# Queries, probabilities and attention sums stored by residue modulo 16

**Trace summary.** One profiled execution on the slowest core, in us unless ns is written; L12 is line 12 of the kernel. 1 busy time (PEld: TensorE's weight loads), 2 busy tenths in 40 slices (PEclk: granted clock), 3 DMA queues, 4 the chain that ended last, 5 costly groups with the idle time before them and its releaser, 6 DMA issues.

```text
span 1160.0 us, 19351 instructions; the slowest of 8 cores (1122.8 to 1160.0 us)
## 1 busy us (share of the span) xinstructions
PE 1025.8 (88%) x6247; PEld 553.1 (48%) x6320; DVE 525.9 (45%) x909; ACT 453.8 (39%) x791; POOL 235.9 (20%) x248
## 2 busy tenths in 40 slices
PE   1679998999997899999999979887878899979996
PEld 1344444554543343344664445654555666634442
DVE  2565214556663450267316754552524545523333
ACT  2353223444443222444222235653644665621111
POOL 1133102222343460133004410211212121100000
PEclk9989998999998888888899979988988999999998
DMA  9987023576664379500983924999989997524431
GB/s 216 208 192 153 35 95 88 142 168 162 168 191 107 90 127 204 121 1 1 165 137 49 123 37 80 142 131 124 149 107 145 175 160 127 95 107 154 163 135 64
DMA packets 167840, 146.12 MB, mean 126 GB/s; under 512 B 88112, under 2 KB 150832, under 8 KB 162320
## 3 DMA queue, kind: packets, MB, share of 16 engines
q0 software_dynamic: 73936, 55.67, 35.2%
q1 hardware_dynamic: 84528, 75.51, 26.4%
q10 hardware_dynamic: 9280, 13.70, 3.4%
HBM read 165.44 MB, written 34.93 MB: 173 GB/s over the span
## 4 chain that ended last, share of the span: by engine, by line
PE 72%; DMA 12%; issue 6%; ACT 4%; DVE 4%; ACTq 1%; POOL 1%; SPq 0%; DVEq 0%; POOLq 0%
PE ps L637 38%; PE ps L769 11%; DMA arena<-kscr 6%; PE ps L713 6%; DMA arena<-w_in 5%; PE ps L635 5%; PE ps L683 4%; PE ps L700 3%; PE ps L647 1%; PE ps L621 1%; DMA v_own<-arena 1%; ACT arena L869 1%; PE ps L742 1%; ACT arena L899 1%; PE ps L739 0%
## 5 line engine op out<-in xcount | busy, mean ns | idle before, releaser
L637 PE MATMUL ps<-arena 128*128 128x512 bf16 (+1 forms) x2122 | 511.3, 398 | 25.8 <-DMA arena<-w_in 10.7
L637 PEld LDWEIGHTS ps<-arena 128*128 128x128 bf16 (+1 forms) x2176 | 215.2, 101 | 288.0 <-issue 112.5
L1176 POOL TENSOR_TENSOR arena<-arena 128x512 f32<-128x512 f32 (+1 forms) x68 | 100.8, 1483 | 298.3 <-ACT arena L811 296.5
L713 PE MATMUL ps<-arena 128*128 128x344 bf16 (+1 forms) x768 | 152.5, 329 | 4.4 <-issue 1.6
L869 ACT ACTIVATE arena<-ps 128x512 bf16<-128x512 f32 x160 | 93.9, 592 | 109.1 <-PE ps L683 103.0
L769 PE MATMUL ps<-arena 128*128 128x512 bf16 (+1 forms) x565 | 125.2, 382 | 5.9 <-DVE arena L1110 5.4
L1060 DVE TENSOR_TENSOR arena<-arena 128x512 bf16<-128x512 bf16 x160 | 67.5, 424 | 121.1 <-ACT arena L869 120.4
L960 DVE TENSOR_TENSOR arena<-arena 128x256 f32<-128x256 f32 (+1 forms) x68 | 65.6, 965 | 124.7 <-ACT arena L811 124.4
L713 PEld LDWEIGHTS ps<-arena 128*128 128x128 bf16 x768 | 77.6, 104 | 55.3 <-issue 13.3
L683 PE MATMUL ps<-arena 128*128 128x128 bf16 (+2 forms) x288 | 97.2, 423 | 6.3 <-DVE arena L1032 3.7
L798 ACT ACTIVATE arena<-ps 128x512 bf16<-128x512 bf16 (+1 forms) x68 | 39.0, 574 | 155.7 <-PE ps L647 155.7
(11 more groups left out here) (109 smaller groups left out, 907.3 us busy)
## 6 DMA issues: line engine op xcount, KB each, us to landing
arena<-w_in POOLq DMA_DIRECT2D x10, 2048.0 KB, 24.1
arena<-x_halo SPq DMA_DIRECT2D x16, 1024.0 KB, 9.5
arena<-x_own SPq DMA_DIRECT2D x16, 1024.0 KB, 7.6
vscr<-arena ACTq DMA_DIRECT2D x48, 192.0 KB, 6.5
kscr<-ck POOLq DMA_DIRECT2D x8, 1024.0 KB, 32.2
arena<-w_in POOLq DMA_DIRECT2D x8, 1024.0 KB, 15.3
arena<-cv POOLq DMA_DIRECT2D x32, 256.0 KB, 7.2
y_own<-arena SPq DMA_DIRECT2D x8, 1024.0 KB, 4.0
```

What stands on the lines that cost most here:

```text
L637: ins = E.matmul(out=nbank(k)[0:nt, :], lhsT=xnT[:, j, t0:t0 + nt], rhs=W[:, j, :], start=(j == 0), stop=(j == 15))
L713: ins = E.matmul(out=gbank(g), lhsT=WG[w % 3][:, j, cs:cs + 128], rhs=xnT[:, j, t0:t0 + nt], start=(j == 0), stop=(j == 15))
L1176: E.tensor_tensor(out=rt_.rearrange("p (h f) -> p h f", h=8)[0:nt], in0=raw_.rearrange("p (h f) -> p h f", h=8)[0:nt], in1=C, op=ALU.mult) ...
```

**Starting point.**

| | before |
|---|---|
| median of the timed runs | 1155.25 us (1153.46 to 1157.43) |
| span of the profiled execution, slowest core | 1160.0 us |
| spans of all cores | 1122.8 to 1160.0 us |
| PE busy | 1025.8 us (88%) |
| DVE / ACT / POOL busy | 525.9 / 453.8 / 235.9 us |
| L683, score matmuls, 288 recorded | 97.2 us busy |
| L700, value matmuls, 736 recorded | 88.0 us busy |
| L713, gate matmuls, 768 recorded | 152.5 us busy |

**Computes.**

```python
DILATIONS = ((128, 1), (512, 4), (2048, 16))
for window, d in DILATIONS:          # positions of one residue modulo d, in blocks of 128
    s = jnp.einsum('brnqhk,brnshk->brnhqs', qb, kcat) * scale
    mask = band & has_prev           # keys at distances 0, d, 2d, .., window
    p, lse = _softmax_lse(s, mask)
    o = jnp.einsum('brnhqs,brnshk->brnqhk', p, vcat)
return _combine(outs, lses)
```

**Patch.** Positions t = 16 i + r are stored in the order of parity of r, residue r, number i. The copies into QZ bring the queries into that order, the mask tables are permuted on the host, the scores come out of TensorE in that order, so PTf holds the probabilities in it, and XY keeps the sums in it; the final product (FM) writes them back in order of position. Keys and values are read as before. Every moving operand is then read in runs of 64, 32, 16 or 8 elements. The number of matmuls and their columns are unchanged.

```diff
@@ -571,36 +571,58 @@
             kind, c, t0, nt = GTILES[g]
             return GPIECES.index((kind, c // 2 * 2)), 128 * (c % 2)
 
+        def by_residue(a):
+
+            return a.rearrange("p (i r z) -> p z r i", r=8, z=2)
+
+        def keys(hp, k0, step):
+            return KT[:, hp, sl(k0, 128, step)]
+
+        def queries(hp, r, i0, n):
+
+            v = QZ[hp % 2].rearrange("p e (r i) -> p e r i", r=16)
+            return v[:, :, r, i0:i0 + n]
+
+        def places(e, r, i0, n):
+            return XY[:, e].rearrange("p (r i) -> p r i", r=16)[:, r, i0:i0 + n]
+
+        def rq(r):
+
+            return 8 * (r % 2) + r // 2
+
         def unit_scores(u):
+
+            hp, i = u // 20, u % 20
+            every = slice(0, 16)
+            if i < 4:
+                return [(keys(hp, 4 * i + s, 16), queries(hp, slice(rq(4 * i + s), rq(4 * i + s) + 1), 0, 64), 128 * s, 64) for s in range(4)]
+            if i == 4:
+                return [(keys(hp, 1920, 1), queries(hp, every, 0, 8), 0, 128), (keys(hp, 2944, 1), queries(hp, every, 56, 8), 256, 128)]
+            if i < 12:
+                m = i - 5
+                return [(keys(hp, 2048 + 128 * m, 1), queries(hp, every, 8 * m, 16), 0, 256)]
+            r = i % 4
+            four = sl(rq(r), 4, 2)
+            if i < 16:
+                return [(keys(hp, 2048 + r, 4), queries(hp, four, 0, 64), 0, 256)]
+            return [(keys(hp, 2560 + r, 4), queries(hp, four, 32, 32), 0, 128), (keys(hp, 1536 + r, 4), queries(hp, four, 0, 32), 256, 128)]
+
+        def unit_values(u, e):
 
             i = u % 20
             if i < 4:
-                return [(sl(4 * i + s, 128, 16), sl(4 * i + s, 64, 16), 128 * s, 64) for s in range(4)]
+                return [(4 * i + s, slice(128 * s + 64 * e, 128 * s + 64 * e + 64), places(e, slice(rq(4 * i + s), rq(4 * i + s) + 1), 0, 64)) for s in range(4)]
+            half = [slice(0, 8), slice(8, 16)]
             if i == 4:
-                return [(slice(1920, 2048), slice(0, 128), 0, 128), (slice(2944, 3072), slice(896, 1024), 256, 128)]
+                return [(v, slice(c + 128 * e + 64 * par, c + 128 * e + 64 * par + 64), places(e, half[par], i0, 8)) for (v, c, i0) in ((16, 0, 0), (24, 256, 56)) for par in range(2)]
             if i < 12:
                 m = i - 5
-                return [(slice(2048 + 128 * m, 2176 + 128 * m), slice(128 * m, 128 * m + 256), 0, 256)]
+                return [(17 + m, slice(256 * e + 128 * par, 256 * e + 128 * par + 128), places(e, half[par], 8 * m, 16)) for par in range(2)]
             r = i % 4
+            four = sl(rq(r), 4, 2)
             if i < 16:
-                return [(sl(2048 + r, 128, 4), sl(r, 256, 4), 0, 256)]
-            return [(sl(2560 + r, 128, 4), sl(512 + r, 128, 4), 0, 128), (sl(1536 + r, 128, 4), sl(r, 128, 4), 256, 128)]
-
-        def unit_values(u, e):
-
-            i = u % 20
-            if i < 4:
-                return [(4 * i + s, slice(128 * s + 64 * e, 128 * s + 64 * e + 64), sl((s % 2) * 512 + (4 * i + s) // 2, 64, 8)) for s in range(4)]
-            if i == 4:
-                return [(v, sl(c + 128 * e + par, 64, 2), slice(512 * par + o, 512 * par + o + 64)) for (v, c, o) in ((16, 0, 0), (24, 256, 448)) for par in range(2)]
-            if i < 12:
-                m = i - 5
-                return [(17 + m, sl(256 * e + par, 128, 2), slice(512 * par + 64 * m, 512 * par + 64 * m + 128)) for par in range(2)]
-            r = i % 4
-            c = (r % 2) * 512 + r // 2
-            if i < 16:
-                return [(29 + r, slice(256 * e, 256 * e + 256), sl(c, 256, 2))]
-            return [(33 + r, slice(128 * e, 128 * e + 128), sl(c + 256, 128, 2)), (25 + r, slice(256 + 128 * e, 384 + 128 * e), sl(c, 128, 2))]
+                return [(29 + r, slice(256 * e, 256 * e + 256), places(e, four, 0, 64))]
+            return [(33 + r, slice(128 * e, 128 * e + 128), places(e, four, 32, 32)), (25 + r, slice(256 + 128 * e, 384 + 128 * e), places(e, four, 0, 32))]
 
         def unit_mask(u):
             i = u % 20
@@ -679,8 +701,8 @@
                     n = SLOT_OF['QK', u]
                     if n >= 2:
                         E.wait_ge(s_exp, n - 1)
-                    for kt, qs, c, nq in unit_scores(u):
-                        ins = E.matmul(out=ps_unit(u)[:, c:c + 2 * nq].rearrange("p (e q) -> p e q", e=2), lhsT=KT[:, hp, kt], rhs=QZ[hp % 2][:, :, qs], start=True, stop=True)
+                    for ks, qs, c, nq in unit_scores(u):
+                        ins = E.matmul(out=ps_unit(u)[:, c:c + 2 * nq].rearrange("p (e r i) -> p e r i", e=2, i=qs.shape[3]), lhsT=ks, rhs=qs, start=True, stop=True)
                     ins.then_inc(s_qk, 1)
                 elif ev[0] == 'PV':
                     u = ev[1]
@@ -696,8 +718,8 @@
                         E.wait_ge(s_vin[2], 48 * (hp + 1))
                     E.wait_ge(s_pt, u + 1)
                     for e in range(2):
-                        for n, (vt, pc, oc) in enumerate(unit_values(u, e)):
-                            ins = E.matmul(out=XY[:, e, oc], lhsT=Vt[:, vt, 64 * e:64 * e + 128], rhs=PTf[u % 3][:, pc], start=(u % 20 == 0 and n < 2), stop=False, skip_group_check=True)
+                        for n, (vt, pc, to) in enumerate(unit_values(u, e)):
+                            ins = E.matmul(out=to, lhsT=Vt[:, vt, 64 * e:64 * e + 128], rhs=PTf[u % 3][:, pc].rearrange("p (r i) -> p r i", i=to.shape[2]), start=(u % 20 == 0 and n < 2), stop=False, skip_group_check=True)
                     ins.then_inc(s_pv, 1)
                 elif ev[0] == 'G':
                     g, j0, j1 = ev[1], ev[2], ev[3]
@@ -1029,7 +1051,7 @@
             E.memset(QZ[0][64:128, 0], 0.0).then_inc(s_qz, 1)
             E.memset(QZ[0][0:64, 1], 0.0).then_inc(s_qz, 1)
             for h in range(2):
-                E.tensor_copy(out=QZ[0][64 * h:64 * h + 64, h], in_=QTA[64 * h:64 * h + 64, 0, 0:1024]).then_inc(s_qzc, 1)
+                E.tensor_copy(out=QZ[0][64 * h:64 * h + 64, h].rearrange("p (z r i) -> p z r i", z=2, r=8), in_=by_residue(QTA[64 * h:64 * h + 64, 0, 0:1024])).then_inc(s_qzc, 1)
             E.memset(KTsP.rearrange("p h t -> p (h t)"), 0.0).then_inc(s_qs, 1)
             E.wait_ge(s_qs, 2)
             for b in range(4):
@@ -1047,7 +1069,7 @@
                     else:
                         E.wait_ge(s_qk, SLOT_OF['QK', 20 * hp - 21] + 1)
                     for e in range(2):
-                        E.tensor_copy(out=QZ[hp % 2][64 * e:64 * e + 64, e], in_=QTA[64 * e:64 * e + 64, hp, 0:1024]).then_inc(s_qzc, 1)
+                        E.tensor_copy(out=QZ[hp % 2][64 * e:64 * e + 64, e].rearrange("p (z r i) -> p z r i", z=2, r=8), in_=by_residue(QTA[64 * e:64 * e + 64, hp, 0:1024])).then_inc(s_qzc, 1)
                 elif ev[0] == 'XC':
                     hp = ev[1]
                     E.wait_ge(s_pv, 20 * (hp + 1))
@@ -1064,7 +1086,8 @@
                     E.wait_ge(s_rd, hp + 1)
                     for par in range(2):
                         cs = slice(512 * par, 512 * par + 512)
-                        E.tensor_tensor(out=QTA[npp, hp, sl(par, 512, 2)], in0=XYc[e][npp, cs], in1=rD[npp, cs], op=ALU.mult).then_inc(s_fm, 1)
+                        E.tensor_tensor(out=by_residue(QTA[npp, hp, 0:1024])[:, par], in0=XYc[e][npp, cs].rearrange("p (r i) -> p r i", r=8),
+                                        in1=rD[npp, cs].rearrange("p (r i) -> p r i", r=8), op=ALU.mult).then_inc(s_fm, 1)
                 elif ev[0] == 'GY':
                     g = ev[1]
                     nt = GTILES[g][3]
@@ -1384,7 +1407,15 @@
     near = prev * float(valid[1920])
     far = prev[:, 0:64] * valid[16 * i][:, None]
     own = cur + cur * same
-    mt = np.concatenate([far] * 8 + [near, near, cur, cur] + [cur, prev] * 2 + [own, prev + same] * 2 + [own, own, near, near], axis=1)
+    def order(n):
+
+        return np.arange(n).reshape(n // 16, 8, 2).transpose(2, 1, 0).reshape(-1)
+
+    def order4(n):
+        return np.arange(n).reshape(n // 4, 4).T.reshape(-1)
+    o1, o2, o4, o8 = order(128), order(256), order4(128), order4(256)
+    mt = np.concatenate([far] * 8 + [near[:, o1]] * 2 + [cur[:, o1]] * 2 + [np.concatenate([cur, prev], axis=1)[:, o2]] * 2 +
+                        [np.concatenate([own, prev + same], axis=1)[:, o8]] * 2 + [own[:, o4]] * 2 + [near[:, o4]] * 2, axis=1)
     return tab.reshape(128, -1), np.ascontiguousarray(mt.astype(np.float32))
```

**After the run.** Slower: a run takes 1.4% more time than it did.

The changed kernel takes 1171.03 us (median, 1167.38 to 1172.76) beside 1156.34 us for the kernel before: the ratio is 1.0142, with a 95% interval of 1.0109 to 1.0175. It is 1.4% slower, about 16 us, where 1130 us was forecast.

What follows compares the result with a forecast made beforehand. TensorE was taken to set the pace in attention: 45 us saved on score and value matmuls, less 20 us taken back by cached-key loads and other waits, leaves 25 us, hence 1130 us, range 1110 to 1149 us.

Steps and rivals of the forecast that it cites:

- TensorE's saving: Attention score and value matmuls: operands in order of use save 45 us over eight head pairs.
- the guessed 0.45: Dilation-16 score units: 0.93 to about 0.45 us each, keys still sixteen apart, saving 1.9 us per head pair.
- Runs of 16 are free: Row-order units on TensorE: reading runs of 16 instead of 256 costs nothing.
- the strongest way to a loss: Row-order score units: TensorE breaks at every run of 16, cache loads swallow the rest, 1160 us; slower overall given 0.05.
- VectorE's own accesses cost 1 to 3 us per head pair: VectorE's query copies and final products: gathering with a larger step adds perhaps 1 to 3 us per head pair.
- Nearly all of it off the path, since VectorE is under half busy: VectorE's added time in attention: nearly all hidden, as VectorE is under half busy.
- Part of the gain lost to the cached keys and other waits: Attention: cached-key loads, with a busier DMA, and waits between ScalarE and VectorE take back 20 us.

Runs made afterwards that it cites:

- the product with the residue inner: Changed kernel with the final product's loops swapped, writing 2 elements apart and reading sums 64 apart: 1150.53 us, ratio 0.9968 to the kernel before.

**Why the prediction was wrong.**

The main cause: the final product on VectorE (64 partitions x 512 results, 32 times) writes its bf16 results 16 elements apart and takes 2425 ns instead of 724 ns. That is 50 us more of VectorE's busy time (71.8 less 21.5 us; 32 times 1.70 us would be 54, but the two products of a pair overlap a little), in pairs of 4.48 us, ahead of the mask multiplies, gate products and outputs of the decoding sequences that TensorE waits for. With only this product put back to its old form, which leaves the result in the order of residues, the changed kernel takes 1137.8 us instead of 1171.0 us (0.987 of the kernel before, interval 0.9808 to 0.9932, instead of 1.0142). With only this write put into the kernel before, that kernel goes from 1155.0 to 1190.2 us (1.0318, interval 1.0261 to 1.0376).

The traces of all eight cores give the account of the attention, from its first score matmul to the first matmul of the output projection, in us as means over the cores:

| | length | TensorE busy | waits behind VectorE | waits for cached keys | waits behind ScalarE | granted clock |
|---|---|---|---|---|---|---|
| before | 326.6 | 286.9 | 14.6 | 12.5 | 8.1 | 0.95 |
| changed | 345.6 | 252.7 | 68.9 | 5.2 | 13.6 | 0.88 |
| changed, with the old product | 307.5 | 239.7 | 29.2 | 21.9 | 13.2 | 0.92 |
| before, with the dear write | 369.6 | 297.2 | 56.0 | 2.0 | 7.2 | 0.90 |

**TensorE's saving: right in kind, and its size in part by luck.** The forecast was 45 us less of score and value matmuls. In the changed kernel their busy time fell from 97.2 and 88.0 us to 71.0 and 69.4, 44.8 us in all, but at a lower granted clock. With the old product it was 66.2 and 65.9 us, 53 us less than before. The starts at full clock say the same. The four score matmuls of a dilation-16 unit went from 0.93 to 0.25 us, not to the guessed 0.45, though their keys are still read 16 apart; a score unit of dilation 4 from 0.46 to 0.22; value units from 0.39 to 0.22 (dilation 4) and from 0.42 to 0.23 (dilation 16). For eight head pairs with four score units at 0.68 us less, eight at 0.24, and value units, eight at 0.17 and four at 0.19, that is an estimate of 54 us. The part that was sized too small and the lower clock cancelled.

**Runs of 16 are free: right.** The forecast took the row-order units as unharmed, and named their slowing as the strongest way to a loss. They kept 0.22 us for 512 columns. The loss came from another engine, which the forecast did not name as a way to it.

**VectorE's own accesses cost 1 to 3 us per head pair: wrong.** This is the step that failed. Measured: four products at 1.70 us more and two query copies at 0.66 us more (415 to 1070 ns) are 8.1 us per head pair, or 7.6 us by busy time. The price was guessed from neither row nor run. The query copy, which only reads 16 apart, came out at 1.04 ns per element (1070 / 1024); the product, which writes 16 apart, at 4.7 ns (2425 / 512).

**Nearly all of it off the path, since VectorE is under half busy: wrong.** The page after still has VectorE at 51% of the span, though in the stretch from 683 to 1030 us, which holds the attention, it is busy for 217 of 347 us (164 before), and on the slowest core TensorE waited 64.2 us there for mask multiplies, gate products and outputs of the decoding sequences. In the kernel before these waits are 15.5 us, with the old product 26.7 us. The mask multiply and the gate product start only behind the pair of products, and TensorE's instructions too stand in a fixed order, so the first missing result stops it: in one place of the trace it ran dry 1.6 us after the block of products had begun (765.90 us; its last matmul ended at 767.47), for want of the gate product that began at 770.56 us. A block of 4.48 us in one place cannot be hidden by idle time elsewhere. Of the 50 us, 31 us (1.0142 less 0.987, of 1156) to 37 us (1.0318 less 1, of 1155) reached the end.

**Part of the gain lost to the cached keys and other waits: right in kind, too small.** The forecast let them take back 20 us of 45. In the changed kernel they took next to nothing, since VectorE held TensorE up first (5.9 us of wait). With the old product they came forward: the wait on core 0 was 28.3 us against 20.5 in the kernel before, on core 3 13.7 against 3.5, on core 7 18.0 against 7.2. By the table above, the new order with the old product saves 47.2 us of TensorE's busy time (286.9 to 239.7) and gives back 29: 14.6 us in waits behind VectorE, 9.4 for the cached keys, 5.1 behind ScalarE. As a mean over the cores the attention gets 19 us shorter; the kernel, timed by its slowest core, gains 1.3%, about 15 us, and not the 25 us of the forecast. So even without the dear write the forecast would have been some 10 us too low.

**The clock.** The slowest core was granted 0.929 of full speed in the changed kernel and 0.945 with the old product; in the attention alone the means are 0.88 and 0.92. In the timeline after, gate matmuls that started 0.15 us apart (four in 0.59 us before 767.08) took 0.29 us each (four in 1.14 us from 777.73) right behind waits of 3.74 and 3.60 us: the two levels, 2.4 and 1.2 GHz. The stalls thus cost more than their own length: with the write of this product as the only difference, TensorE's busy time in the attention is 252.7 instead of 239.7 us, and in the kernel before 297.2 instead of 286.9, at clocks of 0.88 against 0.92 and 0.90 against 0.95.

The Trainium skill, "SBUF — State Buffer", section "Specifications (TRN2)", says that SBUF has lines of 16 bytes, of which an access pattern should use at least two elements before it goes on, or pay. The dear write agrees: bf16 results 16 apart are 32 bytes apart, each in a line of its own, and cost 2425 ns, while results 2 apart are 4 bytes apart, four to a line, and cost 724. The size of the price is not the same for every access: the copy of the queries also reads one element per line, and needs 1.04 ns per element where the dear write needs 4.7. TensorE does not keep to the same bound: queries 4 apart, two to a line, still took 0.46 us against 0.22, and there the measurement decides. The same section gives PSUM lines of 8 bytes; sums written two fp32 apart took 0.39 us against 0.22 when written side by side, which agrees.

For the copy of the queries a second rule bears on the loss. The Trainium skill, "VectorE: DVE Perf Modes", section "Mode 2×_1P — pack two bf16 into one 32-bit read", asks for neighbours in memory (a step of 1) before one read takes two bf16 elements. That the copy took 415 ns with side-by-side reads and 1070 ns with a step of 16 agrees in direction; how much of the 655 ns is this and how much the lines, no run separates.

**What to carry to other kernels.**

When data are put into a new order, list every instruction that translates between the orders, on every engine, and take its price from a run or a row of the same access pattern, writes apart from reads. If a translation must stay, try its loops the other way round: the same product took 2425 ns writing 16 apart and 1265 ns reading 64 apart. Ask of an engine with idle time not how busy it is on average but how long a block its consumers can wait out; in the place shown here that was 1.6 us.

**What the runs showed of the hardware.**

- VectorE, 64 x 512 bf16 results from two fp32 inputs: 724 ns with results 2 apart; 1265 ns with results 2 apart and inputs 64 apart; 2425 ns with results 16 apart; 2438 ns with results 16 apart and inputs 8 apart. A write far apart costs about 3.3 ns more per element ((2425 - 724) / 512), a pair of reads far apart about 1.1 ns ((1265 - 724) / 512).
- TensorE at full clock, 512 moving columns: 0.22 us in runs of 16, 64 or 256, 0.46 us with single elements 4 apart. Four matmuls of 128 columns: 0.93 us with elements 16 apart, 0.25 us in runs of 64, with the weights 16 apart in both.
- GpSimd's small copies: the cast of 64 x 4 elements takes 183 ns in the median in either kernel, but its longest was 2141 ns after and 1169 ns before:

```profile
L1253 POOL CAST arena<-arena x64: 179/183/2141, 692.7 to 1004.8; 64x4 bf16<-64x4 f32 x64
```

The Trainium skill, "SBUF — State Buffer", section "Terms", says that VectorE and GpSimd share one port pair, held for a full instruction. The traces agree only loosely: the longest cast is 1169 ns where a product takes 724 ns (before), 2141 ns where it takes 2425 ns (after), 2897 ns where it takes 2438 ns (the kernel before with the dear write), but also 2444 ns where it takes 1265 ns (the product with the residue inner). So one product does not bound it, and no run here isolated the cause.
